# A hybrid encoder block: one pair of convolution groups moved to TensorE in three prefix tiles, with later loads, filler products and a new order of prefix work

## The chip, the cores and the metric

The kernel runs on the 8 cores of one Trainium2 chip. The time is the device time in microseconds of the slowest core. All cores run the same program on their own data; there is no exchange between them.

## The reference

One layer of a residual block, `x` of shape (4, 4096, 1024) in float32, all weights float32:

```python
h = rmsnorm(x, mix_pre_norm)
u = h @ w_in                      # [z 1024 | x,B,C 1536 | dt 16 | lru y 1024 | lru x 1024 | gates 2048]
y_a = ssd_mixer(u_z, u_xbc, u_dt, ...)   # silu(causal conv of width 4 over x,B,C), chunked scan, gated norm
y_b = rglru_mixer(u_ly, u_lx, ...)       # causal conv of width 4, two 64x64 block gates, linear recurrence
merged = sigmoid(g_a) * (y_a @ w_proj_ssm) + sigmoid(g_b) * (y_b @ w_proj_lru)
x = x + rmsnorm(merged @ w_out, mix_post_norm)
h = rmsnorm(x, ffn_pre_norm)
up = causal_dwconv(h @ w_ffn_up, ffn_conv_w, ffn_conv_b)     # width 3, 6144 channels
x = x + rmsnorm((gelu(up[:3072]) * up[3072:]) @ w_ffn_down, ffn_post_norm)
```

## The kernel before

Each core takes one half of one sequence, 2048 positions, as four own tiles of 512 positions. Since both recurrences need the state of everything ahead, it first runs the 2048 positions before them (zeros for the first half) as four prefix tiles. `MODES = ["S", "S", "S", "H", "F", "F", "F", "F"]`: the S tiles only make the states, the H tile also makes the last chunk's output, the F tiles do the whole layer. F0 is 4, the number of the first F tile.

The five engine programs are written out by hand in the order in which each engine is to work (`prefix_tile`, `halo_tile`, `own_tile` in each program), and events between them are counted by `Tally` and waited for with `wait_ge`. Every engine is in order: what stands behind a waiting instruction waits too.

In a prefix tile, groups of 128 channels lie on partitions and the 512 positions on columns.

- `xb_kept(nx, i)` (TensorE, `fm` at L402): the two channel groups of pair i of x, B, C of the next tile, 8 products of 512 columns each, into a PSUM pair. `xb_in` (ScalarE) writes the newest tap and the bias of the convolution, scaled, to SBUF; `xb_conv` (VectorE) corrects the first 3 columns from `hc_s` and adds the three other taps from PSUM, three instructions for each group; `xb_out` (ScalarE) takes SiLU into `xsT`, `BT` or `CT`.
- `lx_kept`, `lx_in`, `lx_conv`, `lx_cast`: the same for the pairs of the LRU branch, which ends in a bf16 copy. `ri` (TensorE) makes its two gates with the block-diagonal `bd`; `lru_gates`, `lru_exps` (ScalarE), `lru_ix`, `lru_b`, `lru_scan`, `lru_keep` (VectorE) follow.
- `to_tokens` transposes the x groups once all their SiLUs are there, `xs_decay` (VectorE) weights them, `state_in` (TensorE) and `state` (VectorE) add up the state. `norm_in`, `norm_h`, `norm_T`, `norm_out` make the normalised next tile.

At the end of an S tile, TensorE runs `xb_kept(nx, 4)`, `lx_kept(nx, 0)`, `xb_kept(nx, 5)`, `ri(nx, 0)`, `ri(nx, 1)`, and goes on into the next tile. ScalarE runs `xb_in(nx, 4)`, `lru_exps(ti, 3)`, `lx_in(nx, 0)`, `xb_out(nx, 3)`, `xb_out(nx, 4)`, `xb_in(nx, 5)`, `lx_cast(nx, 0)`, `lru_gates(nx, 0)`, `xb_out(nx, 5)`. VectorE runs `xb_conv(nx, 4)`, `lru_b(ti, 3)`, `lx_conv(nx, 0)`, `xb_conv(nx, 5)`, `decays`, `lru_scan(ti, 3)`, `lru_keep(ti, 3)`, and then `xs_decay(nx, 0)` of the next tile.

Five weight groups stay in SBUF for the prefix (`RESIDENT`: the three of x, B, C and the two of the LRU branch), loaded from float32 to bf16 by GpSimd's queue in the order xb 2, xb 0, xb 1, lx 0, lx 1. GpSimd's queue also converts all other weights to a bf16 scratch in memory (`convert`, 8 groups for each tile). SyncE's queue loads x, constants, writes the resident groups to the scratch, and later refills the weight slots. Its program is in order too.

```python
for ti in range(F0):
    for j in range(NJ):
        sp.wait_ge(*on("nm_h", 1, ti, j))
        load_x(ti + 1, j, x_tok[j][:], "d_x", "x_in")
    if ti == 0:
        (rowb second part, 2 MB; then for each resident group: wait for its weights, write it to the scratch)
```

In an F tile, `w_out` (TensorE, L635) is followed by the second norm (`wo_norm` on ScalarE and VectorE) and then `ffn_up`, which begins with `norm_T(2, ti, ...)` (L410).

## Time and profile before

| | |
|---|---|
| median of 3 runs | 1750.2 us (1750.19 to 1753.1) |
| the profiled execution, its own time | 1749.76 us |
| its span on the slowest core (core 3) | 1748.2 us |
| spans of the 8 cores | 1743.7 to 1748.2 us |
| busy share of the span: PE, VectorE, ScalarE, GpSimd | 84%, 70%, 64%, 11% |
| mean granted TensorE clock, as a share of 2.4 GHz | 0.930 to 0.935 |
| prefix, from the start to the first F tile | about 430 us |

The shares are means over stages with different limits. The prefix is about a quarter of the time, and most of the low clock lies there. The span of the profiled execution is what rows are read from; about 1.6 us lie around it, and the execution is 0.4 us under the median.

### The profile page before, as it was taken

The numbers are of one execution on the slowest core, as the hardware profiler recorded it, in microseconds if no ns is written. First come the engines' busy times: TensorE is split into PE (matmuls) and PEld (weight loads), VectorE is DVE, ScalarE is ACT, GpSimd is POOL, SyncE is SP. The second block draws the span as 40 slices with busy tenths as digits, with TensorE's granted clock in tenths as the row PEclk, the third lists the DMA queues.
The fourth block names the chain that finished last, engine by engine and source line by source line (L and its number), as shares of the span: only waits on it lengthen the run. The fifth ranks groups of instructions, "written<-read, shape, count | busy, mean of one in ns | idle before, by whom it ended". The sixth has DMA issues, their size and how long they took to land.

```text
span 1748.2 us, 26521 instructions; the slowest of 8 cores (1743.7 to 1748.2 us)
## 1 busy us (share of the span) xinstructions
...
## 2 busy tenths in 40 slices
...
GB/s 227 200 154 104 141 107 139 106 110 119 73 97 97 193 119 99 169 86 181 97 97 232 130 145 121 185 128 73 217 121 141 149 121 124 106 140 161 133 157 97
DMA packets 79946, 235.87 MB, mean 135 GB/s; under 512 B 5442, under 2 KB 51778, under 8 KB 60356
## 3 DMA queue, kind: packets, MB, share of 16 engines
q1 hardware_dynamic: 31828, 195.09, 32.7%
q0 software_dynamic: 47984, 39.10, 21.6%
...
## 4 chain that ended last, share of the span: by engine, by line
PE 55%; ACT 16%; DVE 13%; issue 12%; DMA 2%; POOL 1%; another core or an unknown queue 0%; ACTq 0%; DVEq 0%; POOLq 0%
PE ps_pair L402 33%; PE ps_pair L810 7%; ACT s_gen L1007 6%; DVE s_gen L1595 4%; PE ps_pair L749 3%; PE ps_pair L493 3%; PE ps_pair L635 3%; DMA s_slot<-w_in 2%; ACT L1007 2%; DVE s_h_tok L1595 2%; DVE s_gen L1737 2%; ACT s_regA L1007 2%; ACT s_ya_tok L1007 1%; PE ps_pair L825 1%; DVE s_ybuf L1592 1%
## 5 line engine op out<-in xcount | busy, mean ns | idle before, releaser
L1595 DVE SCALAR_TENSOR_TENSOR s_gen<-ps_pair,s_cvec,s_gen 128x510 f32<-128x510 f32 (+3 forms) x690 | 465.4, 740 | 96.1 <-ACT s_edge L1007 90.0
L402 PE MATMUL ps_pair<-s_regB,s_slot 128*128 128x512 bf16 (+2 forms) x1968 | 421.7, 373 | 17.6 <-DVE s_gen L1595 8.7
L402 PE MATMUL ps_pair<-s_hT,s_slot 128*128 128x512 bf16 (+2 forms) x1552 | 343.0, 377 | 29.4 <-DMA s_slot<-w_in 9.2
L1007 ACT ACTIVATE s_gen<-ps_pair,s_cvec 128x512 f32<-128x512 f32 x294 | 212.0, 772 | 192.4 <-PE ps_pair L402 145.2
L402 PEld LDWEIGHTS ps_pair<-s_regB,s_slot 128*128 128x128 bf16 x1968 | 193.2, 100 | 230.7 <-issue 35.4
L402 PEld LDWEIGHTS ps_pair<-s_hT,s_slot 128*128 128x128 bf16 x1552 | 150.7, 100 | 203.9 <-issue 58.0
L2241 POOL TENSOR_TENSOR s_regA<-s_gen 128x512 bf16<-128x512 f32 x96 | 124.5, 1297 | 734.0 <-ACT s_gen L1007 731.5
L1007 ACT ACT_TABLE_LOAD x111 | 142.4, 1283 | 36.5 <-DMA s_x_tok<-x 10.4
L810 PE MATMUL ps_pair<-s_slot,s_regA 128*128 128x512 bf16 x672 | 154.0, 389 | 2.9 <-POOL s_regA L2241 2.9
L1007 ACT ACTIVATE s_ya_tok<-ps_pair 128x512 bf16<-128x512 f32 (+2 forms) x49 | 36.5, 744 | 181.4 <-PE ps_pair L635 132.2
L1007 ACT ACTIVATE s_gen<-s_gen 128x512 f32<-128x512 f32 (+1 forms) x144 | 112.5, 781 | 18.1 <-DVE s_gen L1595 13.4
L810 PEld LDWEIGHTS ps_pair<-s_slot,s_regA 128*128 128x128 bf16 x672 | 67.0, 100 | 84.9 <-issue 11.1
L749 PE MATMUL ps_pair<-s_hT,s_slot 128*128 128x258 bf16 x768 | 92.2, 280 | 12.6 <-DVE s_gen L1595 9.4
L410 PE MATMUL ps_pair<-s_ident,s_h_tok 128*128 128x128 bf16 (+1 forms) x392 | 38.5, 262 | 63.2 <-DVE s_h_tok L1595 60.7
L749 PEld LDWEIGHTS ps_pair<-s_hT,s_slot 128*128 128x128 bf16 x768 | 75.4, 100 | 28.8 <-issue 15.9
L1007 ACT ACTIVATE s_gen<-ps_pair,s_cst 128x512 f32<-128x512 f32 x128 | 77.5, 688 | 15.1 <-PE ps_pair L477 9.5
L476 PE MATMUL ps_pair<-s_xcb,s_bd 128*128 128x512 bf16 x48 | 21.9, 455 | 53.7 <-ACT s_xcb L1007 46.5
L1007 ACT ACTIVATE s_gen<-s_gen,s_cst 128x512 f32<-128x512 f32 (+1 forms) x72 | 64.1, 921 | 2.5
L2241 POOL TENSOR_TENSOR s_hc_l<-s_halo_l,s_cvec 128x24 f32<-128x24 f32 x8 | 1.9, 243 | 548.3 <-DVE s_gen L1592 459.6
L410 PEld LDWEIGHTS ps_pair<-s_ident,s_h_tok 128*128 128x128 bf16 (+1 forms) x392 | 30.9, 118 | 74.6 <-issue 73.4
L1592 DVE TENSOR_TENSOR s_gen<-ps_pair,s_rowb 128x1024 f32<-128x1024 f32 (+2 forms) x33 | 31.3, 961 | 44.9 <-ACT s_ya_tok L1007 44.7
L402 PE MATMUL ps_pair<-s_y_aT,s_slot 128*128 128x512 bf16 (+1 forms) x304 | 61.5, 345 | 0.6 <-DVE s_y_b L1592 0.6
...
## 6 DMA issues: line engine op xcount, KB each, us to landing
...
```

What stands on the lines that cost most here:

```text
L402: mm = pe.do.matmul(out, w[:, kc, co:co + 128], act_T[:, kc, cs], start=(kc == 0), stop=(kc == 7))
L410: mm = pe.do.transpose(bankb[b][:, kc * m:(kc + 1) * m], h_tok[j % 2][rows_of(j), kc * 128:(kc + 1) * 128], ident[rows_of(j), 0:m])
L476: pe.do.matmul(bank[2 * pr], bd[:, ch, :], xcb_of(ti, ch), start=True, stop=True)
L493: mm = pe.do.matmul(bank[b], hT_of(ti)[:, kc, j * 128:(j + 1) * 128], w[:, kc, :], start=(kc == 0), stop=(kc == 7))
L635: mm = pe.do.matmul(bank[b], mergedT[:, kc, j * 128:(j + 1) * 128], w[:, kc, :], start=(kc == 0), stop=(kc == 7))
L749: mm = pe.do.matmul(pair[pr][:, a, 0:258], w[:, kc, (c % 4) * 128:(c % 4) * 128 + 128], hTw[:, kc, 256 * a:256 * a + 258], start=(kc == 0) ...
L810: mm = pe.do.matmul(bank[j], fT[:, kb * 8 + k8, j * 128:(j + 1) * 128], w[:, k8, :], start=(kb == 0 and k8 == 0), stop=(kb == 2 and k8 == 7))
L1007: return act.do.activation(out=out, in_=in_, func=func, **kw)
L1592: return dve.do.tensor_tensor(out=out, in0=a, in1=b, op=op)
L1595: return dve.do.scalar_tensor_tensor(out=out, in0=a, scalar=s, in1=b, op0=op0, op1=op1)
L1737: dve.do.tensor_tensor_scan(out=xcf(ch), data0=lru_a(ti, ch), data1=lru_i(ti, ch), initial=lru_h[:, ch:ch + 1], op0=ALU.mult, op1=ALU.add) ...
L2241: return pool.do.tensor_tensor(out=out, in0=a, in1=b, op=op)
```

## The change

Six edits, all in the order of work or in who does it:

1. For pair 4 (x groups 4 and 5, or `XB_PAIRS[4]`) of tiles 1, 2 and 3, TensorE does the convolution: `xb_in` becomes one copy of the raw values to SBUF, `xb_taps` multiplies them by four 128x128 float32 diagonals for each group (8 products of 512, 509, 510 or 511 columns) and adds `hc_s` with two products of 3 columns; `xb_out` takes SiLU with the bias from PSUM. `xb_conv` of that pair is gone from VectorE. The diagonals (512 KB) lie where the second part of `rowb` will be.
2. SyncE: the loads of x for tile 1 and all that follows wait for the weights lx 0; the second part of `rowb` is loaded after the last diagonal product; the resident groups are written to the scratch in tile 1 and not in tile 0.
3. `bd` is loaded as 16 blocks of 64 columns (512 KB for 1 MB), and spread by two copies over zeroes that GpSimd writes.
4. Ahead of `norm_T(2, ti, 0)` of each F tile, TensorE does 16 products of 512 columns of constants (`idle_products`), whose result nobody reads.
5. Order in the prefix: on VectorE `dt_bias` before `lru_b(ti, 1)`, `lru_b(ti, 2)` before `lx_conv(ti, 3)`, in the H tile the norms 2 and 3 and `xs_decay(ti, 3)` earlier; on ScalarE in the first tile `xb_out(0, 4)` behind `lx_cast(0, 0)`.
6. Waits on each event of a set in place of the last one.

```diff
+        def idle_products(b, n):
+            pe.wait_ge(*on("bd"))
+            for _ in range(n):
+                pe.do.matmul(bank[b], ident, bd[:, 0:4, :].rearrange("p c d -> p (c d)"), start=True, stop=True)
...
+        def xb_taps(ti, i):
+            u0, u1 = pairs(ti)[i]
+            pe.wait_ge(*on("taps"))
+            pe.wait_ge(*on("const"))
+            pe.wait_ge(*on("hc_s", ti))
+            pe.wait_ge(*on("xb_in", ti, u0))
+            for u in (u0, u1):
+                out = bank[2 * xb_pr(ti, i) + u % 2]
+                v = PE_UNITS.index(u)
+                pe.do.matmul(out, taps[:, v, 3, :], xb_acc(ti, u), start=True, stop=False)
+                for k in range(3):
+                    pe.do.matmul(out[:, 3 - k:T], taps[:, v, k, :], xb_acc(ti, u)[:, 0:T - 3 + k], start=False, stop=False)
+                mm = pe.do.matmul(out[:, 0:3], EYE, hc_s[:, u, :], start=False, stop=True)
+            mm.then_inc(*up("p_in", "xb_tap", ti, u0))
...
             xb_kept(nx, 4)
             lx_kept(nx, 0)
+            xb_taps(nx, 4)
             xb_kept(nx, 5)
...
-                        norm_T(2, ti, 0, 0)
+                        norm_T(2, ti, 0, 0, 16)
...
+            if on_pe(ti, i):
+                ACT(xb_acc2(ti, u0), pair[xb_pr(ti, i)][:, :, :], AF.Copy)
...
+                if on_pe(ti, i):
+                    act.wait_ge(*on("xb_tap", ti, u0))
+                    ACT(dst, pair[xb_pr(ti, i)][:, u % 2, :], AF.Silu, bias=cvec[:, O_CBS + u:O_CBS + u + 1]).then_inc(*up("a_in", "xb_fn", ti, u))
...
+        xb_out(0, 2)
         xb_out(0, 1)
-        xb_out(0, 2)
         xb_in(0, 4)
         xb_out(0, 3)
         xb_in(0, 5)
-        xb_out(0, 4)
         lx_in(0, 0)
         xb_out(0, 5)
         lx_cast(0, 0)
+        xb_out(0, 4)
...
             lru_ix(ti, 1)
+            dt_bias(nx)
             lru_b(ti, 1)
-            dt_bias(nx)
...
             lru_ix(ti, 2)
+            lru_b(ti, 2)
             lx_conv(ti, 3)
-            lru_b(ti, 2)
...
+            norm_h(1, nx, 2)
             xs_decay(ti, 2)
-            norm_h(1, nx, 2)
+            norm_h(1, nx, 3)
             lru_keep(ti, 0)
-            norm_h(1, nx, 3)
             state(ti, 0)
             cb_out(ti, 3)
             lru_ix(ti, 1)
+            xs_decay(ti, 3)
             lx_conv(ti, 2)
...
-        dve.do.tensor_copy(out=bd[:, :, :], in_=bdf).then_inc(*up("v_const", "bd"))
+        for h in range(2):
+            hs = slice(h * 64, (h + 1) * 64)
+            dve.do.tensor_copy(out=bd[hs, :, hs], in_=bdf[hs, :, :]).then_inc(*up("v_const", "bd"))
...
+        sp.wait_ge(*on("w_res", "lx", 0))
         for ti in range(F0):
             for j in range(NJ):
                 sp.wait_ge(*on("nm_h", 1, ti, j))
                 load_x(ti + 1, j, x_tok[j][:], "d_x", "x_in")
             if ti == 0:
-                sp.do.dma_start(out=rowb[:, R_PN1:NRB], in_=d_rowb[:, R_PN1:NRB]).then_inc(*up("d_rows", "rows", by=16))
+                sp.do.dma_start(out=taps, in_=d_taps).then_inc(*up("d_taps", "taps", by=16))
+            if ti == 1:
                 for i, g in enumerate(RESIDENT):
...
+        for i in PE_PAIRS:
+            sp.wait_ge(*on("xb_tap", F0 - 1, XB_PAIRS[i][0]))
+        sp.do.dma_start(out=rowb[:, R_PN1:NRB], in_=d_rowb[:, R_PN1:NRB]).then_inc(*up("d_rows", "rows", by=16))
```

## Rows read from the trace of the kernel before

**Rows 1.** Busy time by window: PE, PEld, DVE, ACT, POOL, clock, DMA share, GB/s.

```profile
104.00:189.00 85.00, 56.55 (x318) 27.86 (x318) 69.84 (x100) 71.86 (x107) 14.33 (x22) 0.80 1.08 122
```

**Rows 2.** Timeline of SyncE's queue, 0 to 130 us: start, length, line, transfer.

```profile
24.82 4.06 SPq L2346 DMA_DIRECT2D s_x_tok<-x  x4
28.94 0.78 SPq L2365 DMA_DIRECT2D s_rowb<-rowb  x1
29.80 41.99 SPq L2368 DMA_DIRECT2D wscr<-s_slot  x4
```

**Rows 3.** DMA queues of the page: packets, MB, time as share of 16 engines.

```profile
q1 hardware_dynamic: 31828, 195.09, 32.7%
q0 software_dynamic: 47984, 39.10, 21.6%
```

**Rows 4.** Timeline of PE in the first tile; in brackets the idle time ahead.

```profile
42.43 8.26 PE L402 MATMUL ps_pair<-s_hT,s_slot 128*128 128x512 bf16 x40 [0.50 <-DMA s_slot<-w_in]
61.29 8.70 PE L402 MATMUL ps_pair<-s_hT,s_slot 128*128 128x512 bf16 x32 [7.05 <-DMA s_slot<-w_in]
```

**Rows 5.** Timelines of DVE and ACT in the first tile.

```profile
56.28 4.03 DVE L1595 SCALAR_TENSOR_TENSOR s_MT<-ps_pair,s_cvec,s_MT 128x509 f32<-128x509 f32 x6
76.83 1.22 DVE L2218 CAST s_bd<-s_gen 128x2048 bf16<-128x2048 f32 x1
87.95 2.36 DVE L1592 TENSOR_TENSOR s_regA<-ps_pair,s_dec 128x1024 bf16<-128x1024 bf16 x2 [3.89 <-PE ps_pair L501]
95.46 1.06 ACT L1007 ACTIVATE s_ya_tok<-s_x_tok 128x1024 bf16<-128x1024 f32 x1
```

**Rows 6.** Timeline of PE at the end of the first S tile.

```profile
148.85 10.52 PE L402 MATMUL ps_pair<-s_regB,s_slot 128*128 128x512 bf16 x48
167.63 0.58 PE L476 MATMUL ps_pair<-s_xcb,s_bd 128*128 128x512 bf16 x1 [8.26 <-ACT s_xcb L1007]
```

**Rows 7.** Timeline of PE: float32 products of 128 columns in an F tile, two records each.

```profile
1407.26 0.39 PE L449 MATMUL ps_pair<-s_tri,s_exps 128*128 128x128 f32 x2
1407.48 0.39 PE L448 MATMUL ps_pair<-s_tri,s_exps 128*128 128x128 f32 x2
```

**Rows 8.** Timeline of ACT at the end of the first S tile.

```profile
165.26 1.43 ACT L1007 ACTIVATE s_ybuf<-ps_pair,s_cvec 128x512 f32<-128x512 f32 x2
166.85 1.29 ACT L1007 ACTIVATE s_xcb<-s_gen 128x512 bf16<-128x512 f32 x2
```

**Rows 9.** Timeline of DVE at the end of the first S tile.

```profile
163.39 4.03 DVE L1595 SCALAR_TENSOR_TENSOR s_gen<-ps_pair,s_cvec,s_gen 128x509 f32<-128x509 f32 x6
167.59 4.03 DVE L1595 SCALAR_TENSOR_TENSOR s_ybuf<-ps_pair,s_cvec,s_ybuf 128x509 f32<-128x509 f32 x6
```

**Rows 10.** Timelines in the H tile: DVE, then PE.

```profile
350.46 0.69 DVE L1691 COPY s_B_tok<-ps_pair 128x1024 bf16<-128x1024 bf16 x1 [1.63 <-PE ps_pair L501]
382.56 0.17 DVE L1592 TENSOR_TENSOR s_gen<-s_gen,s_hc_l 128x6 f32<-128x6 f32 x1 [7.30 <-ACT s_halo_l L1007]
391.52 1.21 DVE L1592 TENSOR_TENSOR s_regA<-s_regA 128x1024 f32<-128x1024 f32 x1
396.66 6.48 PE L402 MATMUL ps_pair<-s_hT,s_slot 128*128 128x512 bf16 x16 [3.06 <-DVE s_ssm_state L1592]
```

**Rows 11.** Timelines behind `w_out` of F tiles 5 and 4: PE, DVE, then ACT.

```profile
957.50 0.61 PE L410 MATMUL ps_pair<-s_ident,s_h_tok 128*128 128x128 bf16 x8 [3.93 <-DVE s_h_tok L1595]
960.52 6.16 PE L402 MATMUL ps_pair<-s_regB,s_slot 128*128 128x256 bf16 x32 [0.94 <-DVE s_regB L1608]
968.39 7.15 PE L402 MATMUL ps_pair<-s_regB,s_slot 128*128 128x256 bf16 x64 [0.82 <-ACT s_regB L1007]
963.60 1.28 DVE L1595 SCALAR_TENSOR_TENSOR s_h_tok<-s_x_tok,s_stat,s_rowb 128x1024 bf16<-128x1024 f32 x1 [0.54 <-ACT s_stat L1007]
619.18 1.06 PE L410 MATMUL ps_pair<-s_ident,s_h_tok 128*128 128x128 bf16 x16
620.96 1.00 ACT L1007 ACTIVATE s_hT<-ps_pair 128x1024 bf16<-128x1024 bf16 x1
```

More of the change, by code:

```diff
@@ L152, in build_program @@
     flag = sb("flag", [128, 1], F32)
+    taps = rowb[:, R_PN1:R_PN1 + len(PE_UNITS) * 512].rearrange("p (u k c) -> p u k c", k=4, c=128)
     cst = sb("cst", [128, NCST], F32)
@@ L261, in xb_home, with on_pe @@
         return two(i % 4)
+    def on_pe(ti, i):
+        return 0 < ti < F0 and i in PE_PAIRS
     def xb_acc(ti, u):
@@ L498, in to_tokens @@
             take(b, ("xst", ti, j), ("xs_c", ti, j) if full(ti, j) else ("xs_dec", ti, j))
-            pe.wait_ge(*on("xb_fn", ti, 7))
+            for c in range(8):
+                pe.wait_ge(*on("xb_fn", ti, c))
             for c in range(8):
@@ L505, in b_tokens @@
             take(b, ("bt", ti), ("b_c", ti))
-            pe.wait_ge(*on("xb_fn", ti, 9))
+            for g in range(2):
+                pe.wait_ge(*on("xb_fn", ti, 8 + g))
             for j in range(NJ):
@@ L526, in front @@
             b = ssd_bank(("cb", ti, j), ("cb_m", ti, j))
-            pe.wait_ge(*on("xb_fn", ti, 11))
+            for u in range(8, 12):
+                pe.wait_ge(*on("xb_fn", ti, u))
             for g in range(2):
@@ L622, in w_out @@
             for j in wo_chunks(ti):
+                for m in range(8 if ti == F0 else 6):
+                    pe.wait_ge(*on("mg_add", ti, m))
                 if ti == F0:
-                    pe.wait_ge(*on("mg_add", ti, 7))
                     pe.wait_ge(*on("merged2"))
                 else:
+                    pe.wait_ge(*on("mg_add", ti, 6, 0 if j in (0, 1) else 1))
                     pe.wait_ge(*on("mg_add", ti, 7, 0 if j in (0, 1) else 1))
@@ L761, in ffn_up @@
                     if c == 0:
-                        norm_T(2, ti, 0, 3)
+                        norm_T(2, ti, 0, 3, 16)
                         norm_T(2, ti, 1, 5)
@@ L952, in own_tile @@
             tally.same(("w_free", k3), after("mg", ti, 7))
-            pe.wait_ge(*on("yT_c", ti, 3))
-            pe.wait_ge(*on("lx_yb", ti, 3))
+            for j in range(NJ):
+                pe.wait_ge(*on("yT_c", ti, j))
+                pe.wait_ge(*on("lx_yb", ti, j))
             merges(ti)
@@ L1075, in xb_in @@
             act.wait_ge(*on(*xb_gens(ti, i)))
-            for u in (u0, u1):
+            if on_pe(ti, i):
+                ACT(xb_acc2(ti, u0), pair[xb_pr(ti, i)][:, :, :], AF.Copy)
+            for u in (u0, u1) if not on_pe(ti, i) else ():
                 ACT(xb_acc(ti, u), pair[xb_pr(ti, i)][:, u % 2, :], AF.Identity, scale=cvec[:, O_CWS + u * 4 + 3:O_CWS + u * 4 + 4],
@@ L1682, in xb_conv @@
             u0 = pairs(ti)[i][0]
-            if not (MODES[ti] == "S" and u0 == 10):
+            if not on_pe(ti, i) and not (MODES[ti] == "S" and u0 == 10):
                 conv("xb", ti, u0, lambda u: xb_acc(ti, u), xb_acc2(ti, u0), hc_s, O_CWS, "v_in")
@@ L1969, in halo_tile @@
             y_scale(ti, 3)
-            xs_decay(ti, 3)
             lru_b(ti, 1)
@@ L2217, in dve_program @@
         dve.wait_ge(*on("bd_in"))
-        dve.do.tensor_copy(out=bd[:, :, :], in_=bdf).then_inc(*up("v_const", "bd"))
+        for h in range(2):
+            hs = slice(h * 64, (h + 1) * 64)
+            dve.do.tensor_copy(out=bd[hs, :, hs], in_=bdf[hs, :, :]).then_inc(*up("v_const", "bd"))
         lx_conv(0, 0)
@@ L2260, in before_s @@
             saved = [("ready",)] if ti == 0 else [("flag_s",)] if ti == F0 else [("xb_in", ti - 1, u0) for u0, _ in XB_PAIRS]
-            used = [("xb_pre", ti - 1, u0) for u0, _ in XB_PAIRS if ti > 0 and not (MODES[ti - 1] == "S" and u0 == 10)]
+            used = [("xb_tap" if on_pe(ti - 1, i) else "xb_pre", ti - 1, u0) for i, (u0, _) in enumerate(XB_PAIRS) if ti > 0 and not (MODES[ti - 1] == "S" and u0 == 10)]
             before_tile("hc_s", ti, halo_s, hc_s, 12, O_CWS, *saved, *used)
@@ L2310, in pool_program @@
             pool.do.memset(t[:], 0.0).then_inc(*up("g_const", "zero0"))
-        for t in (halo_s, halo_l):
+        for t in (halo_s, halo_l, bd):
             pool.do.memset(t[:, :, :], 0.0).then_inc(*up("g_const", "zero0"))
```

29 lines of the change are left out of this document (21 added, 8 removed).

## The prediction

> **What bounds the kernel now.** I read the busy time by window first, then the timelines of the five engines side by side through the prefix, then the stretch behind `w_out` of each F tile. The windows show that no engine is the bound of a prefix tile: in 85 us VectorE is busy 70 and ScalarE 72, TensorE 57 at a mean clock of 0.80 [rows 1]. A tile is a loop through all three, and what counts is who is waited for at each place. The first tile is another stage. There PE waits for weights: 7.05 us ahead of the products of group xb 1 [rows 4]. The F tiles are nearly all PE; only behind `w_out` does it stand still for 3.93 us, and what follows runs slowly [rows 11].
>
> **Later loads.** In the first tile SyncE's queue carries 2 MB of x at 24.8, 2 MB of `rowb` at 28.9 and 1 MB writes of resident groups from 29.8 on [rows 2], beside the weights. What a MB costs comes from the queue totals: 195 MB take 32.7% of 1748 us, 2.9 us for a MB on SyncE's queue; 39.1 MB take 21.6%, 9.7 us for a MB on GpSimd's, which converts [rows 3]. The four weight groups up to lx 0 are 4.2 MB, 40 us. SyncE's part before that landing falls from about 11 MB to 3.7, 21 us of engine time. So an estimate puts xb 1 at 43 to 46 us instead of 61.3 and lx 0 at 53 to 56 instead of 71.8, where the last of the four writes, each behind a landing, is issued (29.80 + 41.99) [rows 2]. The gain is less than those 16 us, as the work ahead is not hurried: xb 0 was late by only 0.50 us at 42.43 [rows 4]. PE comes free for xb 1 at 61.29 - 7.05 = 54.24. The two pairs of 16 products take 7.0 at full clock and lx 0 goes to 65. VectorE then is the one late: its convolution of pair 3 ends at 60.3; pair 4 follows at once, pair 5 ends at 68.8, each 4.2 with its correction; `decays` and `bd` end at 70.2, if its two copies cost what one costs now, 1.22. `lx_in` follows to 71.7, `lx_conv` to 76.0, the cast, the gates' products and (new order) `xb_out(0, 4)` to 78.4, `to_tokens` to 80.3. VectorE has it at 87.95 now [rows 5]. Gain 7.6 us. Bounds: 0, if x for tile 1 becomes late; 12, were no engine in the way. Tile 1's x is first read at 95.46 [rows 5], then 88; issued at about 55, its 2 MB have 33 us. Behind it in SyncE's queue stand the diagonals (needed past 150) and x for tile 2; the writes to the scratch move behind that. The `rowb` load waits until tile 3's block is done, and its first reader and the slot refills behind it belong to tile F0. GpSimd's memset of `bd`, about 2 us by its neighbours' size, is covered by the wait for x of tile 0.
>
> The Trainium skill (DMA: Bandwidth & Descriptors, "Queues, rings and completion order") says that each DMA engine takes turns between the queues that have work, packet by packet. By that rule the late x shares with the conversions and has about half of the engines, 12 us for 2 MB, and the first-tile gain stands; this sentence changes no term.
>
> **Taps on TensorE.** Removed from VectorE in each of three tiles: 6 instructions, 4.03, and the correction, together 4.2 us [rows 9]. ScalarE has one copy of 1024 columns for two of 512, about 0.4 less. Added to PE: 8 float32 products of some 511 columns. The trace has float32 products of 128 columns: start to start 0.22 us at the 2.4 GHz level [rows 7], that is four clocks for a column. So 0.86 for each, 6.9 for eight, and 0.3 for the small ones: 7.2 us. PE has the time: it ends its 48 products at 159.4 and idles 8.26 [rows 6]. But the order decides. The block stands ahead of `xb_kept(nx, 5)`. In old times: xb 4 and lx 0 are done at 155.8, the block ends at 163.0, xb 5 at 166.5. ScalarE wants it at 165.26 and gets it at 166.6, so the LRU cast behind it goes from 166.85 to 168.2 [rows 8]. VectorE's convolution of pair 5 starts at 168.4 for 167.34, though its queue is empty from 165.7 on [rows 9]: the 4.2 us freed turn into a wait. `xb_out(nx, 5)` ends at 173.6 and `to_tokens` starts 1.2 later than now; from there VectorE works through to the next norms. So I take +1.2 us in each of the first two tiles. In the third, PE's warmer clock gives it back: VectorE waits there 1.63 us for transposes that stand behind 16 products on PE [rows 10], which a warmer clock shortens by about as much; 0. Sum +2.4. Bounds: -12.6 if VectorE sets the loop and pays out 4.2 three times, +23 if the block runs at 1.2 GHz (below). I take the value nearest the rows: the stretch ahead of the block runs at 0.219 us for 512 columns, the upper level.
>
> **Order.** `lru_b(ti, 2)` and `dt_bias` move into or out of gaps of VectorE, but the next convolution waits for ScalarE either way: 0. In the H tile `xs_decay(ti, 3)` leaves the stretch ahead of `lru_b` (391.52) for the 7.30 us of idleness ahead of 382.56; the state is done 1.15 earlier, and PE's `xb_kept` at 396.66 waits for just that, 3.06 us [rows 10]. The norms give some 0.5. Sum -1.6, bounds 0 and -3. The split waits wait for events of engines that are in order: 0, except that they name pair 4, whose late `xb_out` in tile 0 is in the sum above.
>
> **Filler products.** 16 of 512 columns at 0.216 are 3.45 us. In F tiles 5 to 7 PE idles 3.93 at that place and drops to 1.2 GHz: 32 products of 256 columns take 6.16, and 64 of them 7.15 soon after, so at full clock 3.5 [rows 11]. The filler ends 0.5 before `norm_T` may start and costs nothing. The first columns still start at 960.5 (VectorE's copy), end at 964.0, and the last transposes then wait for `norm_h`, which ends at 964.9 [rows 11]. The 64 products start at 965.9 instead of 968.39. The same sum gives 2.5, 1.8 and 2.0 in the three tiles: -6.3. In tile 4 there is no gap: `norm_T` starts at once at 619.18, so the filler pushes it by 3.45; ScalarE wants its result at 620.96 [rows 11] and gets it at 623.2. All behind it, norm and first columns, is +2.2. Net -4.1, bounds -8 and +2.2.
>
> The Trainium skill (TensorE: Matmul & The Clock Gate, "The HAM clock gate") holds that the slow clock is the default and activity releases it. By that rule constants count like data and the three tiles gain; the trace here shows the fall behind an idle stretch and nothing of what filler does. Were it otherwise the sum would be the fourth case below.
>
> **Sum.** -7.6 + 2.4 - 1.6 - 4.1 = -10.9. The span goes from 1748.2 to 1737.3; with 1.6 around it 1738.9, and 0.4 more to the median: 1739.3 us, rounded 1739.5.
>
> **The rivals.**
> First, slower: the float32 block holds the prefix. At the 1.2 GHz level a product takes twice as long and the block some 14.1; xb 5 comes 6.9 later than in my sum, in three tiles, 21 to 23 us in all where I have 2.4: about 1759. It decides once the block passes about 10.5 us, as each tile then adds 4.4 and eats the 13.3 of the other terms. For it: the mean clock of 0.80 in these tiles, and idle stretches on either side. Against it: the 48 products right ahead run at full clock.
> Second: VectorE's relief pays out. The block starts earlier or xb 5 is not what is waited for; -12.6 in place of +2.4, 1724.5. For it: VectorE is busy 70 of 85 us [rows 1]. Against it: ScalarE is busy 72, and the walk above.
> Third: the later loads give nothing, because x or `bd` or the block of VectorE work takes the place of the wait: 1747. For it: VectorE, not DMA, is the next limit already.
> Fourth: filler keeps no clock up, and tile 4 still pays: 1745.7.
>
> **How the numbers follow.** Forecast 0.55 (own range 1734 to 1746), first rival 0.11, second 0.08, third 0.12, fourth 0.12, and 0.02 outside all. The time is the forecast's. The range 1729 to 1751 leaves out most of the first and second and their tails, about 0.2. A measurement of this kernel tells 0.2%, 3.5 us, from no change: faster is below 1746.7, slower above 1753.7. Forecast, second and fourth are faster (0.75, less a little for the fourth's nearness), half of the third too: 0.79; same 0.09; slower 0.12.
>
> **What would show it.** PE's wait for w_in ahead of xb 1 gone, first `xs_decay` near 80; x for tile 1 landed before 88. Float32 records of about 0.43 us start to start; the block 7.2 long at a clock of 1.0; ScalarE waiting about 1.5 us for PE ahead of pair 5, and VectorE with a new gap there. Prefix tiles of about 86 us. Behind `w_out` in tiles 5 to 7 the 32 products at 3.6 us; in tile 4 the first columns 2.2 later. I would be wrong if the block's clock falls, if SyncE's new wait makes x late, or if the conversions, which hold the DMA share at 1.08 [rows 1], become what the prefix waits for.

## The result, and the profile after

The changed kernel takes 1744.1 us (median of 6 runs, 1742.75 to 1745.66) against 1750.8: ratio 0.9961, 95% interval 0.9948 to 0.9973, so 6.8 us or 0.39% faster. The forecast was 1739.5, its range 1729 to 1751. A second set of five runs, among the experiments, gave 0.9955 (0.9943 to 0.9968). Disturbed runs, in which some cores get a lower clock and take several per cent longer, are left out of all ratios.

Two lines of the page of the changed kernel; `PEclk` is the granted clock in tenths, one digit for 43.6 us:

```profile
span 1742.4 us, 26767 instructions; the slowest of 8 cores (1733.2 to 1742.4 us)
PEclk9879797869999999999999999999999999999999
```

The first line holds a surprise. Before, the eight cores ended within 4.5 us of each other (1743.7 to 1748.2); now they are 9.2 apart. In this execution the slowest core, which is what the time counts, gained 5.8 us, the mean core 9.5. Over the five runs of the second set and the nine of the kernel before beside them the difference is smaller but there: the slowest core went from 1750.0 to 1742.3 (7.7), the mean core from 1747.0 to 1738.1 (8.9), and the spread from 6.0 to 9.1.

So I read the result by stages. A stage runs from VectorE's first norm multiplication of one tile to that of the next, or, within an F tile, from the second norm to the 13th column of the up projection ("norm interval"; in tile 7 to the end of VectorE's last instruction). All stage figures here and in the experiments are means over the eight cores of a profiled execution; for the change, over its two profiled executions (the second is the run `again` below).

| stage | before | after | difference | forecast |
|---|---|---|---|---|
| start to tile 1's norm | 104.1 | 93.8 | -10.3 | -7.6 |
| first tap tile | 84.8 | 84.8 | 0.0 | +1.2 |
| second tap tile | 85.2 | 84.7 | -0.5 | +1.2 |
| third (H tile with the third block's end) | 85.1 | 87.4 | +2.3 | -1.6 |
| tile 4: up to its second norm | 254.0 | 254.7 | +0.7 | 0 |
| tile 4: norm interval | 71.4 | 74.4 | +3.0 | +2.2 |
| tiles 5, 6, 7: norm intervals | 60.2, 59.8, 142.7 | 58.4, 59.2, 141.2 | -3.8 | -6.3 |
| the rest | | | 0.0 | 0 |
| sum | 1742.7 | 1734.1 | -8.7 | -10.9 |

**First tile.** PE, SyncE's queue, VectorE and ScalarE of core 1, the slowest one of the change (the rows of before are of core 3, the slowest there); the rows answer to [rows 4, 2, 5]:

```profile
40.28 5.77 PE L411 MATMUL ps_pair<-s_hT,s_slot 128*128 128x512 bf16 x40
48.32 13.99 PE L411 MATMUL ps_pair<-s_hT,s_slot 128*128 128x512 bf16 x56 [2.26 <-ACT s_exb L1045]
46.26 2.70 SPq L2395 DMA_DIRECT2D s_x_tok<-x  x4
76.84 2.35 DVE L1638 TENSOR_TENSOR s_regA<-ps_pair,s_dec 128x1024 bf16<-128x1024 bf16 x2 [3.52 <-PE ps_pair L533]
85.05 1.06 ACT L1045 ACTIVATE s_ya_tok<-s_x_tok 128x1024 bf16<-128x1024 f32 x1
```

No wait for weights is left among the products. SyncE issues x at 46.26, which is the moment at which lx 0 has landed; I had estimated 53 to 56. The first `xs_decay` is at 76.84, not 80.3. Ahead of xb 1 too the products come sooner: those of xb 0 and its neighbours start at 40.28 instead of 42.43 and take 5.77 for 8.26. Between these two cores that is only 0.50 us of waiting; the rest is the clock, which rose sooner. On three other cores of the kernel before, xb 0 was a real wait, of 8.34, 5.37 and 7.70 us (cores 0, 2 and 4), and in the change no core has it. PE of core 0, before:

```profile
49.04 7.81 PE L402 MATMUL ps_pair<-s_hT,s_slot 128*128 128x512 bf16 x40 [8.34 <-DMA s_slot<-w_in]
```

What decides the length of the stage is VectorE. Its third convolution starts at 53.0 on the mean core instead of 55.6, and the fourth, the first one behind xb 1, at 57.3 instead of 68.1.

**First tap tile**, same core: PE, ScalarE, VectorE; the rows answer to [rows 6, 8, 9]:

```profile
143.27 1.02 PE L488 MATMUL ps_pair<-s_MT,s_rowb 128*128 128x512 f32 x2
144.13 2.73 PE L490 MATMUL ps_pair<-s_MT,s_rowb 128*128 128x509 f32 x6
150.48 3.61 PE L411 MATMUL ps_pair<-s_regB,s_slot 128*128 128x512 bf16 x16
154.25 1.45 ACT L1045 ACTIVATE s_ybuf<-ps_pair,s_cvec 128x512 f32<-128x512 f32 x2 [1.69 <-PE ps_pair L411]
147.64 1.23 DVE L1638 TENSOR_TENSOR s_regA<-s_regA 128x1024 f32<-128x1024 f32 x1 [2.28 <-ACT s_regA L1045]
155.86 0.17 DVE L1638 TENSOR_TENSOR s_ybuf<-s_ybuf,s_hc_s 128x6 f32<-128x6 f32 x1 [2.52 <-ACT s_halo_s L1045]
```

The block runs from 143.27 to 150.48, 7.21 us, the forecast's 7.2. ScalarE waits 1.69 us for pair 5 behind it (forecast 1.5), and VectorE has two gaps here, 2.28 and 2.52, together a little more than the 4.2 us it was freed of.

**F tile 5.** PE of core 1, then of core 4 of the same execution; the rows answer to the PE rows of [rows 11]:

```profile
949.30 3.62 PE L417 MATMUL ps_pair<-s_bd,s_ident 128*128 128x512 bf16 x16
953.39 0.61 PE L426 MATMUL ps_pair<-s_ident,s_h_tok 128*128 128x128 bf16 x8 [0.48 <-DVE s_h_tok L1641]
954.59 0.61 PE L426 MATMUL ps_pair<-s_ident,s_h_tok 128*128 128x128 bf16 x8 [0.59 <-DVE s_h_tok L1641]
956.38 5.32 PE L411 MATMUL ps_pair<-s_regB,s_slot 128*128 128x256 bf16 x32 [1.19 <-DVE s_regB L1654]
963.42 7.15 PE L411 MATMUL ps_pair<-s_regB,s_slot 128*128 128x256 bf16 x64 [0.82 <-ACT s_regB L1045]
```

```profile
949.04 3.65 PE L411 MATMUL ps_pair<-s_regB,s_slot 128*128 128x256 bf16 x32 [1.19 <-DVE s_regB L1654]
954.41 7.15 PE L411 MATMUL ps_pair<-s_regB,s_slot 128*128 128x256 bf16 x64 [0.25 <-ACT s_regB L1045]
```

The filler turns the gap of 3.93 into 0.48, as forecast. But the 32 products then take 3.65 us on core 4 (2.4 GHz throughout) and 5.32 on core 1: there the clock fell to 1.2 GHz on the way, with the same gaps ahead, to a hundredth. What PE did between the filler and these products is three gaps (0.48, 0.59, 1.19) and two short groups of transposes. Core 4's norm interval is 57.7 us, core 1's 59.4. Five cores of eight had the short one, 2.5 less than the 60.2 of before, which is what the sum had for this tile.

**F tile 4.** PE of core 1:

```profile
610.50 3.62 PE L417 MATMUL ps_pair<-s_bd,s_ident 128*128 128x512 bf16 x16
613.95 1.06 PE L426 MATMUL ps_pair<-s_ident,s_h_tok 128*128 128x128 bf16 x16
619.50 3.28 PE L786 MATMUL ps_pair<-s_hT,s_slot 128*128 128x258 bf16 x16 [3.08 <-ACT s_hT L1045]
632.65 8.92 PE L786 MATMUL ps_pair<-s_hT,s_slot 128*128 128x258 bf16 x64 [2.22 <-DVE s_gen L1641]
```

The transposes stand behind the filler and start 3.45 us later. Of the 64 products behind the 2.22 gap, which took 7.35 on all cores before, part ran at 1.2 GHz: 8.92.

### The profile page after: what moved, and what is told of

Its sections match the earlier page's. It is cut to its first block, busy times and chain, and to the rows that moved or that the text cites. A ratio compares the mean times of both kernels' runs of the same rounds, so it can differ in the third digit from the quotient of the medians.

```text
span 1742.4 us, 26767 instructions; the slowest of 8 cores (1733.2 to 1742.4 us)
## 1 busy us (share of the span) xinstructions
PE 1495.4 (86%) x8910; PEld 783.8 (45%) x8910; DVE 1207.2 (69%) x1745; ACT 1121.8 (64%) x1987; POOL 197.7 (11%) x258
## 4 chain that ended last, share of the span: by engine, by line
PE 59%; ACT 16%; DVE 11%; issue 11%; DMA 1%; POOL 1%; ACTq 0%; DVEq 0%; SPq 0%; POOLq 0%
PE ps_pair L411 35%; PE ps_pair L847 7%; ACT s_gen L1045 7%; DVE s_gen L1641 3%; PE ps_pair L671 3%; PE ps_pair L524 3%; PE ps_pair L786 3%; DVE s_h_tok L1641 2%; ACT L1045 2%; PE ps_pair L862 1%; ACT s_ya_tok L1045 1%; ACT s_regA L1045 1%; DVE s_gen L1783 1%; DMA s_rowb<-rowb 1%; PE ps_pair L490 1%
## 5 line engine op out<-in xcount | busy, mean ns | idle before, releaser
L411 PE MATMUL ps_pair<-s_hT,s_slot 128*128 128x512 bf16 (+2 forms) x1552 | 338.2, 373 | 21.0 <-DVE s_gen L1641 5.2
L411 PEld LDWEIGHTS ps_pair<-s_regB,s_slot 128*128 128x128 bf16 x1968 | 193.2, 100 | 231.5 <-issue 37.8
L847 PE MATMUL ps_pair<-s_slot,s_regA 128*128 128x512 bf16 x672 | 154.0, 389 | 2.9 <-POOL s_regA L2290 2.9
L671 PE MATMUL ps_pair<-s_slot,s_regA 128*128 128x512 bf16 x256 | 57.8, 387 | 2.7 <-DVE s_merged L1638 2.3
L1783 DVE TENSOR_TENSOR_SCAN s_gen<-s_gen,s_lru_h 128x512 f32<-128x512 f32 x48 | 58.8, 1267 | 0.0
## 6 DMA issues: line engine op xcount, KB each, us to landing
s_x_tok<-x SPq DMA_DIRECT2D x36, 512.0 KB, 10.9
```

Of the source, the lines that this page charges most:

```text
L411: mm = pe.do.matmul(out, w[:, kc, co:co + 128], act_T[:, kc, cs], start=(kc == 0), stop=(kc == 7))
L671: mm = pe.do.matmul(bank[b], mergedT[:, kc, j * 128:(j + 1) * 128], w[:, kc, :], start=(kc == 0), stop=(kc == 7))
L847: mm = pe.do.matmul(bank[j], fT[:, kb * 8 + k8, j * 128:(j + 1) * 128], w[:, k8, :], start=(kb == 0 and k8 == 0), stop=(kb == 2 and k8 == 7))
L1783: dve.do.tensor_tensor_scan(out=xcf(ch), data0=lru_a(ti, ch), data1=lru_i(ti, ch), initial=lru_h[:, ch:ch + 1], op0=ALU.mult, op1=ALU.add) ...
```

## The experiments

Twelve kernels. They ran in three groups of four, each group on one chip, beside the kernel before (median 1750.8, 1751.2 and 1752.8 us), so it is the ratio that compares. The last three columns are stage means against the change, the mean of its two profiled executions.

| run | ratio to before | 95% interval | tap tiles 1, 2, third | tile 4 norm | tiles 5, 6, 7 norm |
|---|---|---|---|---|---|
| the change, `again` | 0.9955 | 0.9943 to 0.9968 | | | |
| `no_taps` | 0.9944 | 0.9930 to 0.9958 | -0.6, -0.9, -2.1 | +0.4 | -0.3, +0.3, -0.4 |
| `taps_last` | 0.9917 | 0.9896 to 0.9939 | -1.2, -2.0, -3.5 | -0.1 | -0.5, +0.4, -0.1 |
| `taps_twice` | 1.0073 | 1.0058 to 1.0087 | +7.0, +7.3, +6.6 | -0.2 | -0.3, -0.3, +0.8 |
| `no_fill4` | 0.9945 | 0.9933 to 0.9958 | -0.5, +0.1, +0.4 | -1.6 | -0.3, +0.3, -0.5 |
| `no_fill` | 0.9965 | 0.9952 to 0.9978 | -0.2, -0.1, +0.3 | -1.5 | +1.6, +0.7, +1.8 |
| `fill_more` | 0.9949 | 0.9936 to 0.9963 | 0.0, -0.3, +0.8 | 0.0 | +0.4, -0.2, +0.7 |
| `fill_small` | 0.9919 | 0.9903 to 0.9934 | +0.7, +0.1, +0.3 | -0.1 | -0.7, -1.3, -1.0 |
| `loads_early` | 0.9990 | 0.9981 to 0.9999 | +0.4, -0.4, -0.3 | 0.0 | -0.1, -0.1, +1.2 |
| `act_order` | 0.9956 | 0.9941 to 0.9970 | -0.7, 0.0, +0.1 | +0.1 | -0.1, +0.1, +0.3 |
| `h_order` | 0.9956 | 0.9942 to 0.9971 | -0.3, +0.3, +0.7 | +0.2 | -0.7, +0.1, +1.1 |
| `best` | 0.9851 | 0.9837 to 0.9865 | -2.5, -1.8, -3.9 | -2.6 | -0.7, -1.3, -2.0 |

A stage mean of a kernel against itself moves too: between the two executions of the change by up to 0.8 us in a stage. Differences below that say nothing.

### The change again

> The changed kernel once more, on the chip of the three runs below, as their common base. Expected: 1744 us, 6 to 7 below the kernel before, and a mean over the cores some 9 below. The trace of the change showed the norm interval of F tiles 5 to 7 short on some cores and long on others (57.7 against 59.4 to 60.2 us in tile 5). If that is chance from run to run, the set of short cores changes here; if it belongs to a core (its data, its place), cores 0, 2, 4, 5 and 7 are the short ones again in tile 5.

The set of short cores changed. In tile 5 cores 1, 3, 4 and 7 had 57.7 us and the others 59.1 to 59.4. Core 1, the slowest in the first execution, was in the middle now. So where the clock falls in a core changes from one execution to the next and does not belong to the core, and the slowest core is the one with the worst of it.

### Taps given back to VectorE

```diff
     def on_pe(ti, i):
-        return 0 < ti < F0 and i in PE_PAIRS
+        return False
...
-            xb_taps(nx, 4)
```

> The changed kernel with the convolution of the pair given back to VectorE in all three tiles; everything else of the change stays. The prediction's theory (the float32 block stands ahead of xb 5 and costs 1.2 us in each of two tiles, 0 in the third): 2 us faster than the change, prefix tiles 1 and 2 shorter by 1.2 each, at ScalarE's pair 5 no wait. What the stages of the two traces say instead (tiles 1 and 2 even, the third 2 us longer with the taps): 2 us faster too, but all of it in the third tile. Rival (VectorE's relief pays out, something else cost the 2 us): slower than the change by up to 12 us.

1.9 us faster than `again` by the ratio, intervals overlapping, so the time alone doesn't settle it. The stages do: 0.6, 0.9 and 2.1 in the three tiles, 3.7 in all on the mean core. The rival of a payout is excluded, and placed as they are, the taps on TensorE cost time. More than half of it lies in the third tile, to which I gave 0. (The stages behind are shorter here too, tile 4 up to its second norm by 1.1, and over all runs the mean core is 5.1 less and the slowest 2.0; no run says what of that the taps do.)

How much of a tile the block itself costs is seen when each tile is cut at the start of the last gate product ahead of the block's place. Means of the eight cores, tiles 1, 2 and third:

| | ahead of the cut | behind it |
|---|---|---|
| before | 44.5, 44.9, 46.0 | 40.3, 40.3, 39.2 |
| the change | 43.4, 43.3, 47.0 | 41.4, 41.4, 40.5 |
| `no_taps` | 43.9, 43.2, 45.7 | 40.3, 40.6, 39.6 |
| `taps_last` (below) | 44.0, 43.0, 46.1 | 39.6, 39.7, 37.8 |
| `taps_twice` (below) | 43.2, 43.4, 46.5 | 48.6, 48.6, 47.6 |

Behind the cut, where the block acts, it costs 1.1, 0.8 and 0.9 us. The other 1.2 of the third tile lie ahead of it, where both kernels do the same work; there the clock falls at other places, and why is not shown. The third tile on core 0, ScalarE and PE of the change, then PE of this run:

```profile
327.60 1.45 ACT L1045 ACTIVATE s_ybuf<-ps_pair,s_cvec 128x512 f32<-128x512 f32 x2 [1.63 <-PE ps_pair L411]
329.78 0.38 PE L507 MATMUL ps_pair<-s_xcb,s_bd 128*128 128x512 bf16 x1 [2.33 <-ACT s_xcb L1045]
333.04 6.11 PE L411 MATMUL ps_pair<-s_regB,s_slot 128*128 128x512 bf16 x16
```

```profile
325.06 0.59 PE L507 MATMUL ps_pair<-s_xcb,s_bd 128*128 128x512 bf16 x1 [8.26 <-ACT s_xcb L1044]
328.75 6.02 PE L411 MATMUL ps_pair<-s_regB,s_slot 128*128 128x512 bf16 x16
```

I had let a warmer clock pay for the third block, through the 16 products ahead of VectorE's transposes. They take 6.11 us with the block and 6.02 without: the clock has fallen in both, although PE's gap ahead is 2.33 instead of 8.26.

### The block behind pair 5

```diff
             lx_kept(nx, 0)
-            xb_taps(nx, 4)
             xb_kept(nx, 5)
+            xb_taps(nx, 4)
...
-            xb_out(nx, 4)
             xb_in(nx, 5)
             lx_cast(nx, 0)
             lru_gates(nx, 0)
+            xb_out(nx, 4)
             xb_out(nx, 5)
```

> The changed kernel with the float32 block behind the products of pair 5 instead of ahead of them on TensorE, and on ScalarE pair 5 in and the LRU cast and gates ahead of pair 4 out. The prediction's theory says that the order of the block turned VectorE's freed 4.2 us a tile into a wait for pair 5: here that wait goes, VectorE starts pair 5 some 2.5 us sooner, and the three tiles gain 2 to 4 us each less what ScalarE's last copies add: 1736 to 1741. Rival: ScalarE sets the end of the tile whatever the order, 1743 to 1745. Rival: the block delays the gates' products behind it, 1745 to 1748.

1735.0 us, and the three tiles 1.2, 2.0 and 3.5 shorter; behind the cut 1.8, 1.7 and 2.7. The order was the fault: the block's place and that of ScalarE's copies, which moved with it. First tap tile of core 0, PE, ScalarE, VectorE:

```profile
146.55 1.02 PE L488 MATMUL ps_pair<-s_MT,s_rowb 128*128 128x512 f32 x2
153.76 0.38 PE L507 MATMUL ps_pair<-s_xcb,s_bd 128*128 128x512 bf16 x1
158.18 1.01 PE L542 MATMUL ps_pair<-s_ident,s_BT 128*128 128x128 bf16 x8 [3.40 <-ACT s_regX L1045]
151.16 1.43 ACT L1045 ACTIVATE s_ybuf<-ps_pair,s_cvec 128x512 f32<-128x512 f32 x2
153.10 0.15 DVE L1638 TENSOR_TENSOR s_ybuf<-s_ybuf,s_hc_s 128x6 f32<-128x6 f32 x1
```

The same 7.2 us of block now lie where PE was idle; ScalarE takes pair 5 without a wait, and VectorE goes from one convolution to the next at 153.10 with no gap, 59.8 us into the tile; on core 1 of the change it was 62.0 (155.86), with 2.52 waited. What is awaited now is ScalarE's last copies, 3.40 us ahead of the transposes. Against the kernel without taps the relief of VectorE is worth 3.0 us on the mean core (0.6, 1.1, 1.3), of 12.6 us of work removed. Why not more, the window of this tile suggests; columns are the window, its length, then busy time of PE, its weight loads, VectorE, ScalarE and GpSimd, clock, DMA share, GB/s:

```profile
93.00:175.00 82.00, 59.97 (x332) 31.26 (x338) 65.22 (x92) 71.33 (x106) 12.41 (x22) 0.83 1.11 165
```

ScalarE is busy 71.3 of 82 us, for 71.9 of 85 before [rows 1]: next to nothing was taken from it, and it is what is awaited last. That it is now the limit is argued, not tested.

### The block twice

```diff
             for u in (u0, u1):
...
-                pe.do.matmul(out, taps[:, v, 3, :], xb_acc(ti, u), start=True, stop=False)
+                for _ in range(2):
+                    pe.do.matmul(out, taps[:, v, 3, :], xb_acc(ti, u), start=True, stop=False)
...
```

> The changed kernel with the float32 block computed twice over, 14.3 us instead of 7.2, at its place ahead of pair 5. The prediction's first rival priced a block of 14.1 us at 1759, from 6.9 us more in each of three tiles where the block is already on the path: by that theory 1744 + 3 x 7 = 1765 at most, 1759 if some slack is left in each tile, and every prefix tile 5 to 7 us longer. Rival (the block lies beside VectorE's and ScalarE's work): below 1750.

PE and ScalarE of core 0:

```profile
145.77 1.02 PE L489 MATMUL ps_pair<-s_MT,s_rowb 128*128 128x512 f32 x2
160.28 3.61 PE L411 MATMUL ps_pair<-s_regB,s_slot 128*128 128x512 bf16 x16
160.51 1.27 ACT L1046 ACTIVATE s_regX<-ps_pair,s_cvec 128x512 bf16<-128x512 f32 x2 [6.61 <-PE ps_pair L492]
```

The block lasts 14.5 us, 7.3 more, and the tiles are 7.0, 7.3 and 6.6 longer, 7.2, 7.2 and 7.1 of it behind the cut: all of the addition arrives. Ratio 1.0073 against 0.9958 for the change, 20 us. At the place where the change puts it, the block has no slack left; my rival of a block of 14.1 us had the mechanism and, at 1759, a price 5 us too low (1.0073 of 1750.8 is 1763.6). The single block costs 2.8 us behind the cut over three tiles, net of VectorE's relief; of what is added to it nothing is hidden.

### Filler: none in tile 4, and none at all

```diff
-                        norm_T(2, ti, 0, 3, 16)
+                        norm_T(2, ti, 0, 3)
```

> The changed kernel without the 16 filler products in F tile 4, with them in tiles 5 to 7. Theory: in tile 4 TensorE has no gap at that place, so the products only push the transposes back by 3.45 us, of which 3.0 reached the next stage on every core: 3 us faster than the change, tile 4's norm interval back from 74.5 to 71.5 us. Rival (the products keep the clock up for what follows and the 3 us come from elsewhere): no change or slower.

The second kernel also leaves out the 16 products of tiles 5 to 7.

> The changed kernel without any filler products. Theory: tiles 5 to 7 give back the 3.8 us that the stages of the two traces show, tile 4 gains 1.8 (as without its filler alone): 1745 to 1747, and the norm intervals of tiles 5 and 6 at 60.2 and 59.6 on every core. Rival (filler keeps no clock up and the 3.8 came from elsewhere): 1742, as without tile 4's filler.

In tile 4 the filler costs 1.6 and 1.5 us on the mean core, half of what the stage had lost. The rest, 1.4, is the clock: without filler there, it still fell among the 64 products behind the 2.22 gap on most cores (`no_fill4`: norm interval 73.1 on six of eight, 71.6 and 71.8 on two), where the kernel before had 71.4 on all eight. Why it falls now, where PE's products are the same as before, the runs don't show. In tiles 5 to 7 the filler is worth 1.6, 0.7 and 1.8 on the mean core: 4.1 us, not 6.3; the expectation's 60.2 "on every core" missed, they were 59.1 to 60.8. By the ratios the two kernels differ by 0.0020, 3.5 us, the intervals just touching.

### More filler, and less

```diff
-                        norm_T(2, ti, 0, 0, 16)
+                        norm_T(2, ti, 0, 0, 18)
                         norm_T(2, ti, 1, 2)
+                        take(4, ("nm", 2, ti, 2), ("nm_c", 2, ti, 2))
+                        idle_products(4, 4)
...
-                        norm_T(2, ti, 2, 4)
+                        norm_T(2, ti, 2, 4, 5, taken=True)
```

> The changed kernel with more filler products at the same place of F tiles 5 to 7, into the gaps that the first 16 left: 18 instead of 16 ahead of the first transposes, 4 between the second transposes and the first columns (gap 0.59 us), 5 ahead of the third transposes. In the change, identical cores part here: on some the 32 products behind the 1.19 us gap take 3.65 us, on others 5.06 or 5.3, the clock falling among them, and the interval is 57.7 or 59.4. Theory (the small gaps left decide it): all cores take the short form in tiles 5 and 7, gain 1.5 to 3 us on the change's slowest core, 1741 to 1742.5, less spread between cores. Rival (the clock falls for what went before, whatever fills the gaps): no change, 1744. Rival (the extra products overshoot the waits): 1745 to 1746.

The next kernel is the same without the 5 products in the last line.

> The changed kernel with 18 instead of 16 filler products ahead of the first transposes of F tiles 5 to 7 and 4 more between the second transposes and the first columns, and nothing ahead of the third transposes. The run with 5 more products there had no fall of the clock behind the first columns on any core in tiles 5 and 6, but paid 1.1 us for those 5: they stood where TensorE had no gap. Theory: all eight cores now have 57.7 us in tile 5 and the short form in the others, 1741 to 1742.5 on the slowest core. Rival (a fall avoided here comes later in the same tile, as the other intervals of 247.7, 249.4 and 251.1 us suggest): 1743 to 1744, with the norm intervals short and those between them long.

F tile 5, PE of core 0, first with the 5 products, then without:

```profile
955.20 3.65 PE L411 MATMUL ps_pair<-s_regB,s_slot 128*128 128x256 bf16 x32 [0.33 <-DVE s_regB L1657]
958.69 1.24 PE L417 MATMUL ps_pair<-s_bd,s_ident 128*128 128x512 bf16 x5
959.77 1.06 PE L427 MATMUL ps_pair<-s_ident,s_h_tok 128*128 128x128 bf16 x16
961.65 7.15 PE L411 MATMUL ps_pair<-s_regB,s_slot 128*128 128x256 bf16 x64 [0.82 <-ACT s_regB L1048]
```

```profile
954.39 1.03 PE L417 MATMUL ps_pair<-s_bd,s_ident 128*128 128x512 bf16 x4
955.74 3.65 PE L411 MATMUL ps_pair<-s_regB,s_slot 128*128 128x256 bf16 x32 [0.33 <-DVE s_regB L1657]
959.23 0.61 PE L427 MATMUL ps_pair<-s_ident,s_h_tok 128*128 128x128 bf16 x8
961.11 7.15 PE L411 MATMUL ps_pair<-s_regB,s_slot 128*128 128x256 bf16 x64 [0.25 <-ACT s_regB L1048]
```

With the 5 products tile 5 takes 58.8 us on all eight cores: the fall is gone, but they stand where the transposes could start at once, and cost the 1.1 us. Without them it is 57.7 in tile 5 and 57.9 in tile 6, on all eight cores. So six products, two that close the gap of 0.48 and four that leave 0.33 of the 1.19, decide here whether the clock falls; the two sets were not tried apart. By the ratio 0.9919 it is some 7 us less than the change's 0.9958, more than the 1.5 to 3 that I expected. In the profiled executions the mean core gains 3.1; over all runs it is 5.6 below the change and the slowest core 6.7, each against the kernel before beside it. The intervals between the norms, up to those of tiles 6 and 7, changed by +0.3 and -1.3 on the mean core, so the falls did not just move there.

The Trainium skill (TensorE: Matmul & The Clock Gate, "A second HAM failure mode: psum-queue depth-cycling") tells of a kernel whose short idle times between groups of products, not one long wait, made the clock swing between its two levels. The trace agrees: no gap behind the filler is over 1.19 us, and the clock fell on three cores of eight.

### Two of the load edits undone

```diff
-        sp.wait_ge(*on("w_res", "lx", 0))
...
-            if ti == 1:
+            if ti == 0:
                 for i, g in enumerate(RESIDENT):
```

> The changed kernel with two of its load edits undone: SyncE does not wait for the landing of lx 0 ahead of x for tile 1, and the three writes of resident groups stand ahead of x for tile 2 again. The second rows still wait, and the gates' diagonals stay half as large. Theory (these transfers take the DMA engines from the weights of xb 1 and lx 0): the first tile's 10.6 us gain shrinks to 2 to 5, 1750 to 1752 in all. Rival (the 1 MB of rows and the 0.5 MB of diagonals made the difference): 1744 to 1746. Rival (what gained is the order of pair 4 in the first tile): 1744.

5.1 us slower than the change by the medians, 5.3 in the first stage alone. SyncE's queue and PE of core 0:

```profile
28.57 36.49 SPq L2418 DMA_DIRECT2D wscr<-s_slot  x4
53.60 2.72 PE L411 MATMUL ps_pair<-s_hT,s_slot 128*128 128x512 bf16 x6 [3.40 <-DMA s_slot<-w_in]
64.92 3.63 PE L411 MATMUL ps_pair<-s_hT,s_slot 128*128 128x512 bf16 x16 [1.62 <-DMA s_slot<-w_in]
```

The two waits for weights are back, 3.40 and 1.62 on this core; ahead of xb 1 it is 3.40 to 5.06 on the eight cores. What arrives is that VectorE's fourth convolution, the first behind xb 1, starts at 62.5 on the mean core instead of 57.3: 5.2 us. The other 5 us of the first stage's 10.3 are transfers too, for the most part: the products of xb 1 start here at 53.6 to 56.3, where the kernel before had them at 60.0 to 61.9, and no core waits for xb 0 (39.3 to 40.4). What still differs from before in SyncE's part are the second rows (2 MB, still held back) and the smaller diagonals for the gates; the two were not tried apart.

### ScalarE's old order in the first tile

```diff
-        xb_out(0, 2)
         xb_out(0, 1)
+        xb_out(0, 2)
         xb_in(0, 4)
         xb_out(0, 3)
         xb_in(0, 5)
+        xb_out(0, 4)
         lx_in(0, 0)
         xb_out(0, 5)
         lx_cast(0, 0)
-        xb_out(0, 4)
```

> The changed kernel with ScalarE's old order in the first tile (pair 4 out ahead of lx 0 in and its cast, pair 1 out ahead of pair 2). Theory (the loads gave the first tile's 10.6 us, 5.7 of them x for tile 1 and the three writes, the rest the 1 MB of rows and the smaller diagonals): 1744 to 1745, first tile at most 1 us longer. Rival (the order gave a good part of the other 5 us): 1746 to 1748, first tile 2 to 4 us longer.

No difference by ratio (0.9956), the first stage 0.3 us longer, which is noise. With the run before it, the first tile's gain is, for the most part, that of the transfers.

### VectorE's old order in the third tile

```diff
             norm_h(1, nx, 1)
-            norm_h(1, nx, 2)
             xs_decay(ti, 2)
-            norm_h(1, nx, 3)
+            norm_h(1, nx, 2)
             lru_keep(ti, 0)
+            norm_h(1, nx, 3)
             state(ti, 0)
...
-            xs_decay(ti, 3)
             lx_conv(ti, 2)
             mix_weights(ti, 3)
             y_scale(ti, 3)
+            xs_decay(ti, 3)
```

> The changed kernel with VectorE's old order in the third prefix tile (norms and decay in turns, the last decay behind the scaling). The prediction's theory: the new order gains 1.6 us, so 1745.5 here. Rival, from the stages of the two traces (third tile and what follows 0.4 us longer than before in all): the order gains nothing, 1744.

0.9956, the same as the change; but the forecast of 1.6 us, 0.0009, lies inside the interval, so the ratio can't tell it from the rival's nothing. PE and VectorE of core 0, first of the change, then of this run; the PE row answers to the last of [rows 10]:

```profile
375.43 1.01 PE L597 MATMUL ps_pair<-s_ssm_state_bf,s_CT 128*128 128x512 bf16 x2 [5.59 <-ACT s_ssm_state_bf L1045]
385.46 3.17 PE L411 MATMUL ps_pair<-s_hT,s_slot 128*128 128x512 bf16 x8 [2.69 <-DVE s_ssm_state L1638]
392.73 0.17 DVE L1638 TENSOR_TENSOR s_x_tok<-s_x_tok,s_hc_s 128x6 f32<-128x6 f32 x1 [2.97 <-ACT s_halo_s L1045]
```

```profile
375.29 1.01 PE L597 MATMUL ps_pair<-s_ssm_state_bf,s_CT 128*128 128x512 bf16 x2 [5.58 <-ACT s_ssm_state_bf L1045]
386.48 5.05 PE L411 MATMUL ps_pair<-s_hT,s_slot 128*128 128x512 bf16 x15 [3.42 <-DVE s_ssm_state L1638]
393.35 0.17 DVE L1638 TENSOR_TENSOR s_x_tok<-s_x_tok,s_hc_s 128x6 f32<-128x6 f32 x1 [2.58 <-ACT s_halo_s L1045]
```

From the first row of each, PE has the state 10.03 us later in the change and 11.19 here: the new order makes it 1.16 earlier, as I had read (1.15). At VectorE's next wait, for ScalarE, 0.76 of it is left (17.30 for 18.06). The stage and the one behind it are 0.7 and 0.5 longer here, both of the size of the noise. On the mean core something of the 1.6 may be there; the time doesn't show it, and can't exclude it.

### What gained, together

`taps_last`, `no_fill4` and `fill_small` in one kernel, and 12 filler products in the last tile, ahead of the first down block:

```diff
+            early = ti + 1 == NT and h == 0 and kb == 0
+            if early:
+                take(1, ("dn", ti, h, 1), ("dn_w", ti, h, 1))
+                idle_products(1, 12)
             pe.wait_ge(*on("ff_f", ti, kb * 8 + 7))
```

> The edits that gained, together: the float32 block behind pair 5 with ScalarE's order for it, no filler in tile 4, 18 and 4 filler products in tiles 5 to 7, and 12 in the last tile ahead of the down projection, where TensorE waits 2.88 us for GpSimd and the clock falls on most cores. Theory: 1735.0 of the block behind pair 5, less 1.7 for tile 4, less 1.5 to 3 for the norm intervals and 1.5 for the down projection: 1729 to 1731. Rival (falls of the clock move rather than go): 1732 to 1733.5.

1727.1 us, ratio 0.9851 (0.9837 to 0.9865): 26 us less than before, 2 us below the range I expected. The norm intervals of tiles 5 to 7 take their short form on all eight cores. The last tile, PE of core 1 of the change and of core 0 here:

```profile
1697.18 17.39 PE L847 MATMUL ps_pair<-s_slot,s_regA 128*128 128x512 bf16 x72 [2.88 <-POOL s_regA L2290]
```

```profile
1675.54 15.70 PE L854 MATMUL ps_pair<-s_slot,s_regA 128*128 128x512 bf16 x72 [0.30 <-POOL s_regA L2297]
```

Now the gap ahead is filled, the 72 products take 15.70 for 17.39, and the last stage is 139.2 us on all eight cores, where the change had 139.2 to 142.5: there too the clock fell behind the same gap of 2.88 on most cores and not on all.

## Why the prediction was right, and where it was wrong

The direction, the mechanisms and most of their places held, and the time lies in the range. But the forecast was 1739.5 and the time is 1744.1: four terms of the sum were mis-sized, in both directions, and what they left out is a fifth. That the errors cancel in part is luck, and by the time alone the fourth rival (1745.7) would fit better; it is the stages and the runs that tell them apart.

**Later loads, -7.6: measured -10.3.** The mechanism is shown (`loads_early`: the waits for weights come back and with them 5.3 us). The landing of lx 0 was mis-sized, 53 to 56 for 46.3, by prices of a MB from the queue totals; that didn't reach the sum, because VectorE is indeed the late one behind it. The step that failed is "the work ahead is not hurried". The sum left VectorE's third convolution at its place, and it starts 2.6 us sooner on the mean core (53.0 for 55.6), which is the difference between 7.6 and 10.3. The row behind that step was core 3's, late for xb 0 by 0.50; cores 0, 2 and 4 had waited 8.34, 5.37 and 7.70.

**Taps, +2.4: +3.7 as measured against the same kernel without them** (0.6, 0.9, 2.1), and +2.8 behind the cut (1.1, 0.8, 0.9). The block's length, ScalarE's wait (1.69 for 1.5) and VectorE's new gap came as written, and the 1.2 of the first two tiles is nearly there. That the order costs the gain is shown by `taps_last`. The step that failed is the third tile, where "PE's warmer clock gives it back": the 16 products there took 6.11 us, and 0.9 stayed. In the first two tiles the table of stages shows 0.0 and -0.5 for my +1.2 twice, but there something else gained too: without the taps those tiles are 0.6 and 1.4 shorter than before, and ahead of the cut the change is 1.1 and 1.6 shorter. I gave 0 to the moves of `lru_b` and `dt_bias`; whether these, the split waits or the warmer prefix did it, no run separates.

**Order in the third tile, -1.6: not measurable in the time.** The state is there 1.16 us earlier as written, and 0.4 of it is gone at the next wait. Whether the rest arrives stays open.

**Filler, -6.3 in tiles 5 to 7: -4.1.** The mechanism is shown by the stages (`no_fill`); the size depends on what I had not seen: the small gaps that stay (0.48, 0.59, 1.19) let the clock fall on some cores. I had read the stretch as one gap with a slow stretch behind it. With six products more in these gaps the three stages together are 6.8 us shorter than before, my 6.3 and a little. **In tile 4, +2.2: 1.5** by the filler, and 1.4 more by a fall of the clock behind it that I had no row for; its cause stays open.

**What the sum lacked: the slowest core.** By stages the change took 8.7 us from the mean core; forecast 10.9. The rest, 1 to 2 us (7.7 in the second set, 6.8 in the first), is spread: identical cores now differ by where their clock falls, in steps of some 1.7 us (57.7 or 59.4 in the norm interval of tile 5; 247.8, 249.4 or 251.1 between its end and tile 6's norm), and the time is the worst of eight. Before, seven of eight had the norm intervals of the F tiles alike to 0.5 us.

The rivals: the first, a block too long, did not come, but its mechanism was one doubling away (`taps_twice`). The second, a payout of 12.6, is refuted; even in the right order it is 3.0. The third is refuted by `loads_early`; the fourth by the norm intervals of `no_fill`, where every one of tiles 5 to 7 lost what filler had given.
